# The gate's low part made one panel sooner, and the rotary key copied in two steps, in a four-layer decoder trunk

## The chip, the cores and the metric

The kernel runs on one core of a Trainium2 chip. The metric is the device time of one execution in microseconds (us). Before the change three runs gave 1369.12, 1369.91 and 1370.74 us, so the median is 1369.91 us.

Five engines work side by side: TensorE (PE in the rows, PEld for its weight loads), VectorE (DVE), ScalarE (ACT), GpSimd (POOL) and SyncE (SP), which issues the DMAs. They meet only at semaphores.

## The reference, cut to what matters

A hidden state of 272 tokens (16 meta tokens and 256 of the sequence) by 1024 channels goes through four layers. Each has a mixer and a gated MLP, and each of the two is followed by a layer norm. The mixers are of three kinds: forgetting attention (layers one and four), sliding-window attention (layer two) and multi-head latent attention (layer three). All is float32.

The change touches two places. In forgetting attention a small projection gives one forget gate for each head and token:

```python
proj = h @ w_in
q, k, v, fg = jnp.split(proj, [hd, 2 * hd, 3 * hd], axis=-1)
log_f = jax.nn.log_sigmoid((fg + b_f).astype(jnp.float32))
c = jnp.cumsum(log_f, axis=1)
```

In latent attention each of the 16 heads has 64 key rows of its own, and 32 rotary rows that all heads share:

```python
k_rope = apply_rope(kr[:, :, None, :], cos, sin)
kf = jnp.concatenate([k_nope, jnp.broadcast_to(k_rope, (B, L, MLA_HEADS, MLA_ROPE))], axis=-1)
```

## The kernel before

**Float32 in three products.** TensorE multiplies rounded float32 here, so each operand is split into a high part (the rounded value) and a low part (what rounding left). A product is made of three matmuls: high by high, high by low and low by high. Weights come by DMA in units of 128 by 1024 into a ring of four slots (`raw`); ScalarE writes `w_hi` (line 814) and VectorE writes `w_lo` (line 1233, the helper `tt`, which many other operations of VectorE share). A panel is 128 output channels, or 24 matmuls of 272 columns; it accumulates in one bank of `ps`.

**Order.** Each engine's program is written out by hand in the order in which it runs, and an engine that waits holds up all that stands behind it. No scheduler moves anything.

**Layer one, values and gate.** The first stage makes eight panels of values (`m` = 0 to 7). VectorE takes each panel from its bank (line 1433) and, ahead of each take, makes the `w_lo` of the unit three further on. The gate's weights come with the block of constants; ScalarE writes `gate_hi` (line 964) when it is at panel 1, and VectorE writes `gate_lo` from it (`before_v`). TensorE makes the gate's 24 matmuls (lines 612 to 614, 16 output rows) between panels 2 and 3, once `gate_split` says that `gate_lo` is there.

**Layer three, the shared rotary rows.** VectorE computes the rotated key into rows 0 to 31 of `scores` (`rope_key_rows`). GpSimd copies these rows into partitions 64 to 95 of `keys` for all 16 heads, by four copies of four heads each (line 1194). The buffer `scores` is needed again for the first masked scores, so TensorE may not start the first score before all copies are done (`rope_key`). In the same stretch VectorE rotates two groups of queries (`rope_r`: one multiply in SBUF, one multiply that reads PSUM, four adds into `queries`, all on line 1233). ScalarE's `take_r` for the next group waits for them, and later panels wait for `take_r`.

**The loop over pairs of heads.** For each of eight pairs, TensorE makes the scores of two heads (`score`, line 493), VectorE masks them (`mask_scores`, line 1293, which tells by `masked`), ScalarE takes exponentials (line 864), VectorE scales them (`normalise`: a reciprocal on line 1308 and three multiplications by it on line 1311). TensorE computes the next pair's query and key panels behind the scores; VectorE's `take_k` puts the key panel into `keys` with the line 1233 operation `keys<-ps,h`. The masking of a pair stands ahead of its `normalise`, and `take_k` stands between the `normalise` of its two heads.

Of the kernel before, what the change touches and what calls it, by code (L numbers as in the profile page):

```python
# [34 lines left out]
T = SEQ + N_META  # L35
# [5 lines left out]
HEADS = 16  # L41
# [137 lines left out]
def build_program(nc, x, weights, consts, out):  # L179
    with ExitStack() as ctx:  # L180
        def sb(name, shape, dt=F32):
            return ctx.enter_context(nc.sbuf_tensor(name, shape, dt))

        def sem(name):
            return ctx.enter_context(nc.semaphore(name))
# [24 lines left out]
        scores = sb("scores", [P, 2, SW])  # L210
# [42 lines left out]
        taken, scored, masked = sem("taken"), sem("scored"), sem("masked")  # L253
# [7 lines left out]
        swapped, roped, rope_key = sem("swapped"), sem("roped"), sem("rope_key")  # L261
# [95 lines left out]
        def _(pe):  # L357
# [108 lines left out]
            def from_latent(first):  # L466
                return lambda k: (hid_hi[:, LAT + first + k, :], hid_lo[:, LAT + first + k, :])
# [121 lines left out]
            for a, kind in enumerate(KINDS):  # L589
# [103 lines left out]
                else:  # L693
# [33 lines left out]
                    def swap_rope(r):  # L727
                        pe.wait_ge(bank_free, pr + r + 1)
                        swap(y[:, 2 + r % 2, :])
# [36 lines left out]
                    for m in range(PAIRS + 1):  # L766
                        p = pq + 2 + 2 * m
                        if m == 1:
                            pe.wait_ge(rope_key, 1)
                            pe.wait_ge(vt_copied, 6)  # L770
                        if m:
                            pe.wait_ge(roped, base + 2 + (m - 1) // 2)
                            pe.wait_ge(q_taken, m)
                            pe.wait_ge(bank_free, p)
                            score(a, kind, 2 * m - 2)
                            score(a, kind, 2 * m - 1)
                        if m < PAIRS:
                            panel(sq, uq, pq, 0, 2 + 2 * m, from_latent(0), None, 0)
                            panel(sq, uq, pq, 0, 3 + 2 * m, from_latent(QT), None, 0)
                        else:  # L780
                            lead_o(a, kind, range(0, 5))
                            mix(a, kind, m - 3)
                        if m in (1, 4):
                            swap_rope(2 + m // 4)
                        if m >= 2:
                            turn(a, 2 * m - 4)
                            turn(a, 2 * m - 3)
                        if 3 <= m < PAIRS:
                            mix(a, kind, m - 3)
# [379 lines left out]
        @block.gpsimd  # L1169
        def _(pool):  # L1170
            own = Own(pool, pool_own)
            pool.memset(dec[:].bitcast(F32), 0.0).then_inc(init_done, 1)
            pool.memset(eps[:, 0:1], LN_EPS).then_inc(init_done, 1)
            pool.memset(eps[:, 1:2], RMS_EPS).then_inc(init_done, 1)
            pool.memset(eps[:, 3:4], RMS_EPS * SCALE["mla"] ** -2).then_inc(init_done, 1)
            for buf, value in ((stats, 1.0), (v_tok, 0.0), (probs_t, 0.0), (probs, 0.0)):
                pool.memset(buf[:], value).then_inc(init_done, 1)

            def norm(n, stage):

                pool.wait_ge(mean_copied, n + 1)
                pool.wait_ge(squared, 8 * n + 8)
                for k in range(CENTER_DVE, DC):
                    pool.tensor_tensor(h[:, k, :], h[:, k, :], mean, ALU.subtract).then_inc(centered, 1)  # L1184

            pool.wait_ge(init_done, INITS)
            pool.wait_ge(const_landed, 16)
            for a, kind in enumerate(KINDS):
                if kind == "mla":

                    pool.wait_ge(affine_done, 8 * 2 * a)
                    pool.wait_ge(key_roped, 1)
                    for j in range(4):
                        ins = pool.tensor_copy(keys[64:96, 4 * j:4 * j + 4, :],
                                               scores[0:32, 0, 0:T].unsqueeze(1).broadcast_to([32, 4, T]))
                    ins.then_inc(rope_key, 1)
                    pool.wait_ge(rope_key, 1)
                norm(2 * a, "o")
                pu = LAYERS[a]["up"][2]

                def gate(k, slot, hi, lo):

                    pool.wait_ge(bank_free, k * 2 + (pu + 2 - 2 * FC * a))
                    pool.wait_ge(silu_done, k + 1)
                    if not (isinstance(k, int) and k == 0):
                        pool.wait_ge(hid_ready, k)
                    pool.tensor_tensor(gated[:], y[:, 2 * slot, :], y[:, 2 * slot + 1, :],  # L1207
                                       ALU.mult).then_inc(gate_mul, 1)
                    pool.wait_ge(hid_hi_done, k + 1)
                    pool.tensor_tensor(lo, gated[:], hi.bitcast(F32), ALU.subtract).then_inc(hid_ready, 1)  # L1210

                def gate_turn(least):
                    def turn(i):
                        for n in range(2):
                            if least or n:
                                k = (i * 2 + (n - 1), least + n - 1)
                                gate(i * 2 + (FC * a + n - 1), (n + 1) % 2, hidden(0, k), hidden(1, k))
                    return turn

                turns(pool, 1, gate_turn(0))  # L1220
                turns(pool, SPLIT, gate_turn(2), first=1)
                turns(pool, FC // 2, gate_turn(2 * SPLIT), first=SPLIT)
                gate(FC * a + FC - 1, 1, hidden(0, FC - 1), hidden(1, FC - 1))
                norm(2 * a + 1, "down")
# [3 lines left out]
        def _(dve):  # L1228
# [159 lines left out]
            for a, kind in enumerate(KINDS):  # L1388
                if kind == "fox":
# [45 lines left out]
                    def before_v(i, j):  # L1435

                        m = i * 4 + j
                        if m == 2 and a == 0:
                            dve.wait_ge(const_landed, 16)
                            dve.wait_ge(gate_hi_done, 1)  # L1440
                            tt(gate_lo[:], c("gate_w"), gate_hi[:].bitcast(F32), ALU.subtract).then_inc(gate_split, 1)
                        if m == 4:
                            if a == 0:
                                dve.wait_ge(const_landed, 16)
                                dve.wait_ge(init_done, INITS)
                                own.link(dve.tensor_scalar(neg_sinks[:], c("sinks"), -1.0, None, ALU.mult))
                            decay_guard()
                        if m == 5:
                            decay_quotient()
                        if m == 6:  # L1450
                            decay_steps()
# [330 lines left out]
```

## Time and profile before

| what | value |
|---|---|
| median of three runs | 1369.91 us |
| the profiled execution, its own time | 1368.07 us |
| its span, first to last instruction | 1366.3 us |
| mean granted TensorE clock | 0.993 |
| TensorE busy | 1322.5 us (97%) |
| VectorE busy | 937.2 us (69%) |
| ScalarE busy | 817.7 us (60%) |
| GpSimd busy | 233.0 us (17%) |

The profiled execution took 1.8 us more than its span, and it was 1.84 us faster than the median. The rows below are from this one execution, and times in them count from the span's start.

### The profile page before, as it was taken

The numbers are of one execution on the slowest core, as the hardware profiler recorded it, in microseconds if no ns is written. First come the engines' busy times: TensorE is split into PE (matmuls) and PEld (weight loads), VectorE is DVE, ScalarE is ACT, GpSimd is POOL, SyncE is SP. The second block draws the span as 40 slices with busy tenths as digits, with TensorE's granted clock in tenths as the row PEclk, the third lists the DMA queues.
The fourth block names the chain that finished last, engine by engine and source line by source line (L and its number), as shares of the span: only waits on it lengthen the run. The fifth ranks groups of instructions, "written<-read, shape, count | busy, mean of one in ns | idle before, by whom it ended". The sixth has DMA issues, their size and how long they took to land.

```text
span 1366.3 us, 30063 instructions
## 1 busy us (share of the span) xinstructions
PE 1322.5 (97%) x10437; PEld 1260.8 (92%) x10437; DVE 937.2 (69%) x1865; ACT 817.7 (60%) x1649; POOL 233.0 (17%) x216
## 2 busy tenths in 40 slices
PE   7999999999999999999998999999999999999997
PEld 6888999999987999999987799999999888999996
DVE  3765777765697777775678677776566666777764
ACT  4555676654566676664576667665456655766644
POOL 1000034330000034430010003443000000244400
PEclk9999999999999999999999999999999999999999
DMA  6432355556431355556432135555644233455572
GB/s 256 126 109 77 125 180 184 175 184 196 128 109 47 124 166 188 172 169 205 148 124 77 32 124 170 186 182 170 199 140 154 94 107 126 125 187 187 189 217 81
DMA packets 56724, 202.81 MB, mean 148 GB/s; under 512 B 6208, under 2 KB 8256, under 8 KB 56512
## 3 DMA queue, kind: packets, MB, share of 16 engines
q1 hardware_dynamic: 56640, 201.68, 46.5%
q8 instruction: 54, 0.88, 0.3%
q14 instruction: 30, 0.25, 0.1%
HBM read 200.61 MB, written 1.05 MB: 148 GB/s over the span
## 4 chain that ended last, share of the span: by engine, by line
PE 84%; DVE 8%; ACT 5%; issue 2%; DMA 1%; DVEq 0%; ACTq 0%; SPq 0%
PE ps L379 23%; PE ps L383 23%; PE ps L382 22%; PE ps L528 3%; DVE w_lo L1233 2%; PE ps L546 2%; PE ps L511 1%; PE ps L418 1%; ACT probs L864 1%; PE ps L424 1%; PE ps L421 1%; PE ps L493 1%; ACT w_hi L814 1%; DMA raw<-in_weights 1%; ACT L916 1%
## 5 line engine op out<-in xcount | busy, mean ns | idle before, releaser
L1233 DVE TENSOR_TENSOR w_lo<-raw,w_hi 128x1024 fp32r<-128x1024 f32 x377 | 461.0, 1225 | 236.8 <-ACT w_hi L814 235.1
L379 PE MATMUL ps<-h_hi,w_hi 128*128 128x272 f32 (+1 forms) x1752 | 509.3, 291 | 1.9 <-DVE q_rope L1481 1.0
L383 PE MATMUL ps<-h_hi,w_lo 128*128 128x272 f32 (+1 forms) x1752 | 505.1, 288 | 0.0
L382 PE MATMUL ps<-h_lo,w_hi 128*128 128x272 f32 (+1 forms) x1752 | 501.2, 286 | 0.0
L814 ACT ACTIVATE w_hi<-raw 128x1024 fp32r<-128x1024 f32 x377 | 395.7, 1051 | 168.2 <-PE ps L379 158.5
L379 PEld LDWEIGHTS ps<-h_hi,w_hi 128*128 128x128 f32 x1752 | 329.1, 188 | 8.7 <-issue 5.4
L382 PEld LDWEIGHTS ps<-h_lo,w_hi 128*128 128x128 f32 x1752 | 330.0, 188 | 0.3
L383 PEld LDWEIGHTS ps<-h_hi,w_lo 128*128 128x128 f32 x1752 | 329.3, 188 | 0.0
L379 PE MATMUL ps<-hid_hi,w_hi 128*128 128x272 f32 (+2 forms) x660 | 191.4, 290 | 1.0 <-ACT y L1069 1.0
L382 PE MATMUL ps<-hid_lo,w_hi 128*128 128x272 f32 (+2 forms) x660 | 189.4, 287 | 0.0
L383 PE MATMUL ps<-hid_hi,w_lo 128*128 128x272 f32 (+2 forms) x660 | 189.3, 287 | 0.0
L1207 POOL TENSOR_TENSOR gated<-y 128x272 f32<-128x272 f32 x88 | 134.7, 1530 | 276.8 <-DVE y L1636 262.2
L1184 POOL TENSOR_TENSOR h<-h,y 128x272 f32<-128x272 f32 x24 | 17.9, 773 | 747.3 <-ACT y L913 747.3
L1157 ACT ACTIVATE y<-ps,cst 128x272 f32<-128x272 f32 x176 | 100.3, 570 | 66.9 <-PE ps L383 62.2
L379 PEld LDWEIGHTS ps<-hid_hi,w_hi 128*128 128x128 f32 x660 | 125.2, 190 | 1.8 <-ACT y L1069 1.4
L382 PEld LDWEIGHTS ps<-hid_lo,w_hi 128*128 128x128 f32 x660 | 125.1, 190 | 0.4
L383 PEld LDWEIGHTS ps<-hid_hi,w_lo 128*128 128x128 f32 x660 | 125.2, 190 | 0.0
L1634 DVE SCALAR_TENSOR_TENSOR y<-ps,cst,y 128x271 f32<-128x271 f32 x176 | 87.4, 497 | 32.4 <-ACT y L1157 26.3
L864 ACT ACTIVATE probs<-scores,stats 16x16 f32<-16x16 f32 (+2 forms) x192 | 76.9, 401 | 49.6 <-DVE stats L1293 49.6
L1636 DVE SCALAR_TENSOR_TENSOR y<-ps,cst,y 128x270 f32<-128x270 f32 x176 | 87.8, 499 | 26.8 <-DVE y L1634 26.8
L382 PE MATMUL ps<-hid,w_hi 128*128 128x272 f32 (+1 forms) x288 | 82.0, 285 | 0.0
L383 PE MATMUL ps<-hid,w_lo 128*128 128x272 f32 (+1 forms) x288 | 82.0, 285 | 0.0
(179 smaller groups left out, 1745.6 us busy)
## 6 DMA issues: line engine op xcount, KB each, us to landing
raw<-in_weights SPq DMA_DIRECT2D x377, 512.0 KB, 3.8
cst<-in_consts SPq DMA_DIRECT2D x1, 1795.5 KB, 11.7
h<-in_x SPq DMA_DIRECT2D x2, 544.0 KB, 5.3
out<-h SPq DMA_DIRECT2D x8, 128.0 KB, 1.8
```

Of the source, the lines that this page charges most:

```text
L379: m = pe.matmul(b, whi, xhi, start=n == 0, stop=False)
L382: pe.matmul(b, whi, xlo, start=False, stop=False)
L383: m = pe.matmul(b, wlo, xhi, start=False, stop=n == len(tiles) - 1)
L528: return pe.transpose(b[0:keys_n, col:col + q], pr[0:q, c0:c0 + keys_n], ident[0:q, 0:q])
L546: ins = pe.matmul(ps[HD * s:HD * s + HD, 6, lo:T], v_tok[:, t, col:col + HD], probs_t[:, s, c0:c0 + T - lo], start=n == 0, stop=n == 2)
L814: act.activation(w_hi[slot][:], raw[slot][:], ACT.Copy).then_inc(hi_ready, 1)
L864: ins = act.activation(probs[0:r, hn % 4, PCOL[ch]:PCOL[ch] + hi], scores[0:r, s, SCOL[ch]:SCOL[ch + 1]], ACT.Exp, scale=-1.0, bias=stats[ ...
L1157: act.activation(y[:, j, :], bank(pu + j), ACT.Identity, scale=col(2), bias=col(3)).then_inc(conv_begun, 1)
L1207: pool.tensor_tensor(gated[:], y[:, 2 * slot, :], y[:, 2 * slot + 1, :], ALU.mult).then_inc(gate_mul, 1)
L1233: return dve.tensor_tensor(out_, a_, b_, op)
L1634: own.link(dve.scalar_tensor_tensor(yj[:, 1:T], b[:, 0:T - 1], col(1), yj[:, 1:T], ALU.mult, ALU.add))
L1636: dve.scalar_tensor_tensor(yj[:, 2:T], b[:, 0:T - 2], col(0), yj[:, 2:T], ALU.mult, ALU.add).then_inc(bank_free, 1)
```

## The change

It has two parts.

In layer one VectorE makes `gate_lo` ahead of taking value panel 1, and no longer ahead of taking panel 2. The operation and its waits are the same.

In layer three GpSimd makes only the first of the four copies at once, for heads 0 to 3. It then waits until the first pair of heads has been masked, and makes the three others, whose source is now head 0's rows in `keys`, since `scores` has been overwritten by then. TensorE waits for the first copy alone ahead of the first two pairs' scores, and for one copy more ahead of each second pair after that.

```diff
                     for m in range(PAIRS + 1):
                         p = pq + 2 + 2 * m
                         if m == 1:
-                            pe.wait_ge(rope_key, 1)
                             pe.wait_ge(vt_copied, 6)
+                        if m:
+                            pe.wait_ge(rope_key, (m - 1) // 2 + 1)
...
                     pool.wait_ge(key_roped, 1)
-                    for j in range(4):
-                        ins = pool.tensor_copy(keys[64:96, 4 * j:4 * j + 4, :],
-                                               scores[0:32, 0, 0:T].unsqueeze(1).broadcast_to([32, 4, T]))
-                    ins.then_inc(rope_key, 1)
+                    pool.tensor_copy(keys[64:96, 0:4, :],
+                                     scores[0:32, 0, 0:T].unsqueeze(1).broadcast_to([32, 4, T])).then_inc(rope_key, 1)
                     pool.wait_ge(rope_key, 1)
+                    pool.wait_ge(masked, HEADS * a + 2)
+                    for j in range(1, 4):
+                        pool.tensor_copy(keys[64:96, 4 * j:4 * j + 4, :],
+                                         keys[64:96, 0, :].unsqueeze(1).broadcast_to([32, 4, T])).then_inc(rope_key, 1)
+                    pool.wait_ge(rope_key, 4)
...
                         m = i * 4 + j
-                        if m == 2 and a == 0:
+                        if m == 1 and a == 0:
                             dve.wait_ge(const_landed, 16)
                             dve.wait_ge(gate_hi_done, 1)
                             tt(gate_lo[:], c("gate_w"), gate_hi[:].bitcast(F32), ALU.subtract).then_inc(gate_split, 1)
```

VectorE's queue in layer one, from the third preloaded unit on, stood like this before (`q_rope<-ps` takes a value panel; lines of the kernel before):

```order
L1233 TENSOR_TENSOR w_lo<-raw,w_hi 128x1024 x3
L1433 COPY q_rope<-ps 128x272
L1233 TENSOR_TENSOR w_lo<-raw,w_hi 128x1024
L1433 COPY q_rope<-ps 128x272
L1233 TENSOR_TENSOR w_lo<-raw,w_hi 128x1024
L1233 TENSOR_TENSOR gate_lo<-cst,gate_hi 128x256
L1433 COPY q_rope<-ps 128x272
```

And so it stands now (lines of the changed kernel, four further on):

```order
L1237 TENSOR_TENSOR w_lo<-raw,w_hi 128x1024 x3
L1437 COPY q_rope<-ps 128x272
L1237 TENSOR_TENSOR w_lo<-raw,w_hi 128x1024
L1237 TENSOR_TENSOR gate_lo<-cst,gate_hi 128x256
L1437 COPY q_rope<-ps 128x272
L1237 TENSOR_TENSOR w_lo<-raw,w_hi 128x1024
L1437 COPY q_rope<-ps 128x272
```

`gate_lo` has passed one `w_lo` and one take; those two now stand behind it, and all from the third take on is in its old place.

GpSimd's queue in layer three, between two layer norms (`h<-h,y`), with the semaphores it waits for, stood like this before:

```order
L1184 TENSOR_TENSOR h<-h,y 128x272 x2
L1194 COPY keys<-scores 32x1088 [waits key_roped,affine_done]
L1194 COPY keys<-scores 32x1088 x3
L1184 TENSOR_TENSOR h<-h,y 128x272 [waits squared,mean_copied,rope_key]
L1184 TENSOR_TENSOR h<-h,y 128x272 x2
```

And now:

```order
L1185 TENSOR_TENSOR h<-h,y 128x272 x2
L1194 COPY keys<-scores 32x1088 [waits key_roped,affine_done]
L1199 COPY keys<-keys 32x1088 [waits masked,rope_key]
L1199 COPY keys<-keys 32x1088 x2
L1185 TENSOR_TENSOR h<-h,y 128x272 [waits squared,mean_copied,rope_key]
L1185 TENSOR_TENSOR h<-h,y 128x272 x2
```

The number of copies is the same; three of them have moved behind the masking of the first pair, with nothing else of GpSimd's queue behind them until the layer norm.

## Rows read from the trace of the kernel before

**Rows 1.** Waits of TensorE, 0 to 120 us (total us, times, longest).

```profile
PE ps L612 <- DVE gate_lo L1233: 2.1, 1, 2.1
...
PE ps L505 <- DVE keys L1461: 0.7, 1, 0.7
```

**Rows 2.** Timeline of VectorE, layer one's values (start us, duration us, line, operation).

```profile
17.83 1.23 DVE L1233 TENSOR_TENSOR w_lo<-raw,w_hi 128x1024 fp32r<-128x1024 f32 x1 [3.95 <-ACT w_hi L814]
18.97 0.43 DVE L1433 COPY q_rope<-ps 128x272 f32<-128x272 f32 x1
19.32 1.22 DVE L1233 TENSOR_TENSOR w_lo<-raw,w_hi 128x1024 fp32r<-128x1024 f32 x1
20.45 0.42 DVE L1233 TENSOR_TENSOR gate_lo<-cst,gate_hi 128x256 fp32r<-128x256 f32 x1
```

**Rows 3.** Timeline of ScalarE, same stretch.

```profile
17.70 0.40 ACT L964 ACTIVATE gate_hi<-cst 128x256 fp32r<-128x256 f32 x1
```

**Rows 4.** Timeline of TensorE around the gate, in layers one and four.

```profile
18.53 0.28 PE L383 MATMUL ps<-h_hi,w_lo 128*128 128x272 f32 x1
20.93 0.30 PE L612 MATMUL ps<-h_hi,gate_hi 128*16 128x272 f32 x1 [2.11 <-DVE gate_lo L1233]
...
25.30 0.43 PE L379 MATMUL ps<-h_hi,w_hi 128*128 128x272 f32 x1
...
1027.10 0.29 PE L612 MATMUL ps<-h_hi,gate_hi 128*16 128x272 f32 x1
...
1030.08 0.29 PE L379 MATMUL ps<-h_hi,w_hi 128*128 128x272 f32 x1
```

**Rows 5.** Windows: length, busy us by engine, granted clock, DMA.

```profile
22.34:25.75 3.41, 3.41 (x18) 2.45 (x16) 0.00 (x0) 0.00 (x0) 0.00 (x0) 0.52 0.45 143
739.00:782.00 43.00, 42.18 (x331) 33.46 (x329) 31.53 (x131) 28.43 (x112) 0.00 (x0) 1.00 0.13 39
```

**Rows 6.** Instructions on the tile keys: GpSimd's copies (ns min/median/max).

```profile
L1194 POOL COPY keys<-scores x4: 1298/1302/1985, 704.3 to 708.7; 32x1088 f32<-32x1088 f32 x4
```

**Rows 7.** Groups of VectorE, two stretches (busy us, mean ns).

```profile
L1233 DVE TENSOR_TENSOR queries<-y 32x272 f32<-32x272 f32 x4 | 3.8, 940 | 0.1
...
L1233 DVE TENSOR_TENSOR y<-y,cst 128x272 f32<-128x272 f32 x1 | 1.3, 1330 | 0.0
L1233 DVE TENSOR_TENSOR y<-ps,cst 128x272 f32<-128x272 f32 x1 | 0.4, 428 | 0.0
...
L1233 DVE TENSOR_TENSOR queries<-y 32x272 f32<-32x272 f32 x4 | 1.7, 434 | 0.1
L1233 DVE TENSOR_TENSOR y<-y,cst 128x272 f32<-128x272 f32 x1 | 0.4, 444 | 0.0
```

**Rows 8.** Waits of TensorE, 700 to 735 us.

```profile
PE ps L493 <- DVE keys L1233: 4.2, 3, 1.9
PE ps L379 <- ACT y L1069: 1.0, 2, 0.7
```

**Rows 9.** Timeline of TensorE, layer three.

```profile
711.81 0.62 PE L718 MATMUL ps<-y,cst 128*128 128x272 f32 x2
```

**Rows 10.** Timeline of VectorE, first pair of heads in layer three.

```profile
714.20 0.43 DVE L1233 TENSOR_TENSOR y<-ps,cst 128x272 f32<-128x272 f32 x1
...
716.48 2.36 DVE L1233 TENSOR_TENSOR w_lo<-raw,w_hi 128x1024 fp32r<-128x1024 f32 x2
718.76 0.88 DVE L1233 TENSOR_TENSOR keys<-ps,h 64x272 f32<-64x272 f32 x2
...
723.45 0.69 DVE L1311 TENSOR_SCALAR probs<-probs,rinv 16x16 f32<-16x16 f32 x3
725.25 0.89 DVE L1233 TENSOR_TENSOR keys<-ps,h 64x272 f32<-64x272 f32 x2 [1.10 <-PE ps L383]
...
729.72 0.22 DVE L1293 CUSTOM_DVE_ANT_0 scores<-ps,cst,q_scale 16x16 f32<-16x16 f32 x1
```

**Rows 11.** Groups of VectorE by shape, whole span.

```profile
L1311 DVE TENSOR_SCALAR probs<-probs,rinv 128x272 f32<-128x272 f32 x64 | 22.0, 343 | 0.0
```

## Prediction

> **What bounds the kernel now.** I read the profile's front page first: TensorE is busy 97% of the span, so time can only come out of the few places where it waits or runs slowly. The next view was therefore what TensorE waits for. In the first 120 us one wait is of note apart from the start: 2.1 us for `gate_lo`; the next is 0.7 us [rows 1]. In layer three, from 700 to 735 us, the scores wait three times for `keys`, 4.2 us in all, and panels wait 1.0 us for ScalarE's `y` [rows 8]. From 739 to 782 us TensorE is busy 42.18 of 43.0 us [rows 5], so the loop over pairs is bound by VectorE only at its start.
>
> Then the timelines around both places, for what stands in front. In layer one VectorE works without a break from 17.83 us: a `w_lo`, a take, a `w_lo`, and only then `gate_lo` at 20.45 [rows 2]. TensorE's last panel matmul began at 18.53 and the gate's first at 20.93 [rows 4]. In layer three GpSimd's four copies run from 704.3 us on [rows 6], and VectorE's operations beside them are long: four adds into `queries` took 940 ns each and one `y` 1330 ns, where the same ones took 434 and 444 ns when GpSimd was idle. The `y` that reads PSUM took 428 ns, undisturbed [rows 7].
>
> **The gate, step by step.** `gate_lo` moves into the place of the take at 18.97 [rows 2]. Its source `gate_hi` was finished at 18.10 [rows 3], so it starts there. From its start to the gate's first matmul it took 20.93 - 20.45 = 0.48 us, so that matmul comes at 19.45, **1.48 us sooner**. More than 2.11 us is not to be had, since then TensorE itself is not ready [rows 4].
>
> Behind `gate_lo` now stand a take and a `w_lo`, each 0.35 us later (20.45 + 0.42 less the overlap that all these rows show). The take frees a bank that TensorE wants three panels on; the `w_lo` is of a unit that it wants two panels after the gate, and the gate alone is 3 us of work. Both cost nothing; without that cover, 0.35 us. The next DMA is issued 0.35 us later for the same reason and its weights are wanted later still. The third take ends where it did, so nothing else moves.
>
> **The clock behind the gate.** After the wait the gate's 24 matmuls took 25.30 - 20.93 = 4.37 us. The same 24 in layer four, with no wait ahead, took 1030.08 - 1027.10 = 2.98 us [rows 4]. From 22.34 to 25.75 the granted clock was 0.52, the lower of its two levels (1.2 and 2.4 GHz) [rows 5]. TensorE had just sat idle for 2.11 us. With 0.63 us of idle left I expect the clock to stay up: **1.39 us**. The bounds are 0, if the shorter wait still makes it fall, and 1.39.
>
> Do these 2.87 us reach the end? After the gate's wait TensorE meets none over 0.7 us in the first 120 us [rows 1], and what ScalarE and VectorE do there (the values' copies, the gate's logarithm, the splits) follows TensorE's panels or each other, so all moves together. I book nothing lost.
>
> **The key copies: what they free.** The first copy stays, and with it the long `y`. The three others no longer hold the four adds of the first rotation: 4 x (940 - 434) = 2.0 us [rows 7]. Not all of that arrives. The second rotation's PSUM multiply ran at 714.20 but needs the swap of TensorE, which ran 711.81 to 712.43 [rows 9], so it can come 1.7 us sooner at most. From there two `w_lo` follow, and then `keys` at 718.76 [rows 10], which also needs its panel; that panel's matmuls waited 0.7 us for ScalarE's `y` [rows 8], which comes with the rotation. I take **1.5 us** sooner for the first pair's scores and masks; bounds 0.7 and 1.7.
>
> **What they cost in the new place.** The three copies now start when the first pair is masked, and just then VectorE scales the first head (three multiplications, 0.69 us together, from 723.45 to 724.14) [rows 10]. No row shows such a multiplication beside a GpSimd copy. The bounds: nothing, as with the PSUM `y` (428 against 433 in quiet); or as with the adds, where one that met a whole copy took 1.23 us in place of 0.43, a loss of 0.80. The multiplication reads one tensor, but 272 elements take 343 ns [rows 11], less than the 434 ns of an add of the same length, so it draws on SBUF faster than one element at a time. By that it is nearer to the adds, and I take 0.80 for each of three: 2.4 us. The first head's scaling then ends at 724.14 - 1.5 + 2.4 = 725.04. In the trace `keys` followed at 725.25, after a wait of 1.10 us for TensorE's panel [rows 10]. That wait now takes up most of the loss: `keys` at 725.05, **0.2 us** sooner. From there to the second pair's masks at 729.72 [rows 10] VectorE works without a break, GpSimd is done, and the 0.2 us is what goes on.
>
> Ends: with no loss, `keys` waits for its panel only and comes 1.5 us sooner; with each multiplication held for a full 1.30 us copy [rows 6], 3.9 us, it comes at 726.5, 1.3 us later than now.
>
> The Trainium skill bears on this very point. Its page "SBUF — State Buffer", section "Who interferes with whom", says that VectorE and GpSimd share a second pair of SBUF ports, that a VectorE instruction with two SBUF inputs contends with a GpSimd instruction that reads SBUF, and that a `tensor_scalar` in a two-port mode contends as well, the later one being blocked for the whole instruction. The trace agrees on the first (940 against 434 ns) [rows 7]; no run here shows the second. By that rule the second part is worth the 0.2 us above, and without it 1.5 us.
>
> TensorE's extra waits for a copy ahead of later scores are met long before: the copies end near 725 us, and the third pair's scores come behind the second pair's masks at 729.72 [rows 10]. Each is one more semaphore in TensorE's queue; I book nothing.
>
> **The sum.** 1.48 + 1.39 + 0.2 = 3.07 us off the profiled execution's 1368.07 us gives 1365.0. That execution was 1.84 us faster than the median of the runs, so against the median I forecast 1369.91 - 3.07 = **1366.8 us**.
>
> **Rivals.**
> 1. *The scaling is not held by the copies.* For it: no row shows it held, and the PSUM `y` was not. Against: the 343 ns. Then 1.48 + 1.39 + 1.5 = 4.4 us, 1365.5 us.
> 2. *The slow stretch behind the gate was not there to be saved, or stays.* The trace is one execution; in others the idle time may have met the clock differently, and 0.63 us of idle remain. Then 1.48 + 0.2 = 1.7 us, 1368.2 us. The other low stretches show that this is not rare: the mean granted clock was 0.993, not 1.
> 3. *The copies hold VectorE for longer, and the kernel gets slower.* The first copy, which met a `w_lo`, took 1.985 us [rows 6]. With that for each of three, the first head's scaling ends at 724.14 - 1.5 + 5.96 = 728.6, so `keys` comes 3.35 us later, and less the gate's 2.87 the kernel loses 0.5 us: 1370.4 us. It decides from some 1.8 us a copy. Against it: the three copies that met short operations took 1.30.
> 4. *The gate part does nothing*, since TensorE then meets another wait in the same place. Against it: `gate_hi` and the units are there [rows 3], and I find no other semaphore ahead of the gate. Then 1369.7 us.
>
> **How the numbers follow.** The forecast gets 0.42, the rivals 0.17, 0.30, 0.06 and 0.05. The runs before spread from 0.8 us below to 0.8 above their median, so a measurement can tell about 0.2%, 2.7 us, from no change. The forecast lies 3.1 us below, only just past that: I give it two chances in three to read as faster. Rival 1 reads faster nearly always, rival 2 and rival 4 as the same, rival 3 as the same or slower. That gives 0.48 faster, 0.48 the same, 0.04 slower. The range goes from below rival 1 to above rival 2, with the runs' spread: 1364.8 to 1368.9; outside it are rivals 3 and 4 and the tails of the two.
>
> **What would show it.** In the changed kernel's profile: `gate_lo` near 19.0 us and TensorE's wait for it near 0.6 us; no low clock behind it and the gate's matmuls in about 3.0 us; in layer three the adds into `queries` near 434 ns in both rotations; GpSimd's three copies just behind the first pair's masks; the first head's three multiplications stretched from 0.69 to about 3 us. I am wrong on the clock if the gate still takes over 4 us, wrong on the copies if the three multiplications stay at 0.7 us (then the time is lower), and wrong on the whole if a new wait of TensorE stands in front of the gate or of the second pair's scores.

## The result, and the profile after

The changed kernel took 1362.67 us in the median of eight runs (1361.59 to 1363.95); the kernel before, beside it, 1370.39 us (eight runs, 1364.61 to 1372.41). The ratio is 0.9948 with a 95% interval of 0.9935 to 0.9961. So the kernel is faster by about 7 us, where 3.1 were forecast; 1362.7 us lies 4.1 us under the predicted value and 2.1 us under the range.

The profiled execution of the changed kernel took 1363.50 us (span 1361.7 us, mean granted clock 0.995), 4.57 us less than the one of before. VectorE's line numbers below are four further on than in the kernel before; GpSimd's three later copies have a line of their own (1199).

First the gate. Timeline of VectorE in the changed kernel:

```profile
18.01 1.23 DVE L1237 TENSOR_TENSOR w_lo<-raw,w_hi 128x1024 fp32r<-128x1024 f32 x1 [3.96 <-ACT w_hi L815]
19.15 0.42 DVE L1237 TENSOR_TENSOR gate_lo<-cst,gate_hi 128x256 fp32r<-128x256 f32 x1
19.48 0.43 DVE L1437 COPY q_rope<-ps 128x272 f32<-128x272 f32 x1
```

And the timeline of TensorE, with the gate's first matmul and the first one behind the gate:

```profile
19.62 0.30 PE L612 MATMUL ps<-h_hi,gate_hi 128*16 128x272 f32 x1 [0.64 <-DVE gate_lo L1237]
...
22.63 0.29 PE L379 MATMUL ps<-h_hi,w_hi 128*128 128x272 f32 x1
```

TensorE waits 0.64 us where it waited 2.11 [rows 4], 1.47 us less. The gate takes 22.63 - 19.62 = 3.01 us where it took 4.37. Both are as forecast (1.48 us, and 3.0 us).

Then the key copies. Instructions on the tile `keys` in the changed kernel (ns min/median/max, first and last start):

```profile
L1199 POOL COPY keys<-keys x3: 1087/1103/1357, 718.3 to 720.4; 32x1088 f32<-32x1088 f32 x3
L1194 POOL COPY keys<-scores x1: 1985/1985/1985, 701.2 to 701.2; 32x1088 f32<-32x1088 f32 x1
```

Groups of VectorE, 700 to 712 us and then 718.5 to 720.9 us (busy us, mean ns):

```profile
L1237 DVE TENSOR_TENSOR queries<-y 32x272 f32<-32x272 f32 x8 | 3.5, 434 | 0.2
...
L1315 DVE TENSOR_SCALAR probs<-probs,rinv 128x144 f32<-128x144 f32 x1 | 1.2, 1196 | 0.0
L1315 DVE TENSOR_SCALAR probs<-probs,rinv 16x16 f32<-16x16 f32 x1 | 0.6, 604 | 0.0
...
L1315 DVE TENSOR_SCALAR probs<-probs,rinv 128x272 f32<-128x272 f32 x1 | 0.3, 335 | 0.0
```

All eight adds into `queries` now take 434 ns. Two of the first head's three scalings are held by the copies (0.60 and 1.20 us). In the kernel before, groups of VectorE by shape, whole span, these two were:

```profile
L1311 DVE TENSOR_SCALAR probs<-probs,rinv 128x144 f32<-128x144 f32 x64 | 17.7, 277 | 0.0
L1311 DVE TENSOR_SCALAR probs<-probs,rinv 16x16 f32<-16x16 f32 x64 | 14.3, 223 | 2.3
```

The third, which is the longest in quiet, is not: it keeps its time, and the copy beside it is the one that took 1.36 us where the two before it took 1.09 and 1.10. Timeline of VectorE at the first two pairs:

```profile
714.00 0.89 DVE L1237 TENSOR_TENSOR keys<-ps,h 64x272 f32<-64x272 f32 x2
...
718.80 1.98 DVE L1315 TENSOR_SCALAR probs<-probs,rinv 16x16 f32<-16x16 f32 x3
720.71 0.88 DVE L1237 TENSOR_TENSOR keys<-ps,h 64x272 f32<-64x272 f32 x2
...
725.17 0.22 DVE L1297 CUSTOM_DVE_ANT_0 scores<-ps,cst,q_scale 16x16 f32<-16x16 f32 x1
```

The scalings take 1.98 us in place of 0.69 [rows 10], a loss of 1.29 us where the prediction had 2.4. The first keys come 4.76 us sooner than before (714.00 against 718.76), the second ones 4.54, the second pair's masks 4.55. Some 3.1 us of it were there already at the first copy (704.3 in [rows 6], 701.2 now). The rest, 1.5 us, is what the copies gave in this pair of profiles, where 0.2 were forecast. Yet TensorE does not wait less. Its waits from 700 to 735 us:

```profile
PE ps L493 <- DVE keys L1237: 2.9, 2, 1.9
PE ps L493 <- POOL keys L1199: 2.3, 1, 2.3
PE ps L379 <- ACT y L1070: 0.2, 1, 0.2
```

That is 5.4 us; before it was 4.2 + 1.0 = 5.2 us [rows 8]. The 2.3 us stand ahead of the second pair's scores, at 721.84. The view names the copies, whose last one ends there (720.38 + 1.36), but these scores need the first copy alone; what they need and get just then is the `keys` of 720.71, behind the held scalings.

What did change is the clock. Windows over the low stretches of the kernel before (length, busy us by engine, granted clock, DMA), besides the one behind the gate [rows 5]:

```profile
722.00:725.40 3.40, 3.40 (x16) 3.34 (x15) 1.93 (x11) 2.71 (x13) 0.00 (x0) 0.50 0.55 206
735.60:739.00 3.40, 3.40 (x15) 3.17 (x14) 2.83 (x16) 2.11 (x9) 0.00 (x0) 0.50 0.42 145
783.40:786.80 3.40, 2.95 (x18) 2.16 (x17) 0.00 (x0) 0.40 (x2) 0.00 (x0) 0.50 0.00 0
```

And of the changed kernel, where these two and one at the very end of the span are the only ones:

```profile
731.00:734.40 3.40, 3.40 (x16) 3.17 (x15) 2.83 (x16) 2.03 (x9) 0.00 (x0) 0.50 0.48 139
778.80:782.20 3.40, 3.07 (x18) 2.26 (x17) 0.00 (x0) 0.28 (x1) 0.00 (x0) 0.50 0.00 0
```

0.50 is the lower of the two levels, 1.2 of 2.4 GHz. In this pair of profiles the changed kernel has lost not one such stretch but two: the one behind the gate, and the one at 722 us, which fell on the panel that the second pair's keys waited 1.10 us for [rows 10]. The prediction had taken that wait as given. A second trace of the changed kernel, further below (`after_again`), has its low stretches elsewhere.

### The profile page after: what moved, and what is told of

It is laid out like the page before. It is cut to its first block, busy times and chain, and to the rows that moved or that the text cites. A ratio compares the mean times of both kernels' runs of the same rounds, so it can differ in the third digit from the quotient of the medians.

```text
span 1361.7 us, 30064 instructions
## 1 busy us (share of the span) xinstructions
PE 1317.3 (97%) x10437; PEld 1256.4 (92%) x10437; DVE 936.2 (69%) x1865; ACT 816.8 (60%) x1649; POOL 232.7 (17%) x216
## 4 chain that ended last, share of the span: by engine, by line
PE 81%; DVE 8%; ACT 6%; issue 3%; DMA 1%; POOL 1%; ACTq 0%; DVEq 0%; POOLq 0%; SPq 0%
PE ps L379 22%; PE ps L383 21%; PE ps L382 21%; PE ps L528 3%; DVE w_lo L1237 2%; PE ps L546 2%; PE ps L511 2%; ACT probs L865 1%; PE ps L418 1%; ACT w_hi L815 1%; PE ps L424 1%; PE ps L421 1%; DMA raw<-in_weights 1%; POOL gated L1211 1%; PE ps L493 1%
```

## The experiments

The kernel before ran again beside every group of runs; the mean over these 76 executions (clock 0.990 to 0.998, mean 0.9918) is 1369.67 us. In them 0.001 of mean clock goes with 1.03 us (slope of a straight line through the 76).

Two theories were set against each other. The **clock theory** says that idle time of TensorE brings a low clock some microseconds later, and that what the change gained beyond its waits is low stretches that no longer come. The rival is the **wait theory**: the gate's and the key copies' waits alone carry the gain, with the copies worth 1.5 us in place of 0.2.

### One part at a time

`gate_alone` is the kernel before with the gate's part of the change only:

```diff
-                        if m == 2 and a == 0:
+                        if m == 1 and a == 0:
```

> Only the gate's low part is moved; the key copies stay as before. The two profiled executions put the gate's share at 2.9 us (1.5 us of wait and 1.4 us of slow clock behind it). Theory 1 (the shares of the two profiles are the whole effect, and the rest of the measured 7 us is chance in the runs before): 2.5 to 3.2 us faster than before in the same rounds. Theory 2 (the runs before lose time to the low clock in more places than the profiled one did, and the shorter waits spare it there): more than 3.5 us faster, with a higher mean granted clock than the runs before.

Measured: 1366.72 us (12 runs), ratio 0.9985 (0.9971 to 0.9999). Mean clock 0.9927. In its trace the gate takes 2.99 us, and low stretches are left at 718.9, 732.6 and 780.4 us.

`keys_alone` has only the split copies, the gate as before.

> Only the key copies are split; the gate's low part stays as before. By the two profiles this is worth 1.5 us. Theory 1 (those shares are all): 1.2 to 1.8 us faster. Theory 2 (the clock in the loop over pairs): 3 us or more, since the waits at the loop's start are shorter and the low clock behind them goes in most executions, not in one. My forecast of 0.2 us would show as no difference.

Measured: 1366.02 us (12 runs), ratio 0.9975 (0.9963 to 0.9988), mean clock 0.9939. Its scalings are held as in the changed kernel (0.60 and 1.20 us). TensorE around the gate, in its timeline:

```profile
20.79 0.30 PE L612 MATMUL ps<-h_hi,gate_hi 128*16 128x272 f32 x1 [2.08 <-DVE gate_lo L1237]
...
23.78 0.28 PE L379 MATMUL ps<-h_hi,w_hi 128*128 128x272 f32 x1
```

The wait of 2.08 us is there, and the gate takes 2.99 us: in this execution the low stretch did not come. So the wait makes it likely and does not bring it every time: of the four traces here with this wait unfilled (the first one of before, `before_again`, this one and `before_loop_filled`) three have it.

Against the mean of the kernel before beside them, 1369.58 us, the gate's half gains 2.4 us between the means and the copies' half 3.7, with 95% intervals of about 1.2 and 0.9 to either side. The gate's half is near the 2.87 us that were forecast for it. The copies' half is far above its 0.2, and above the 1.5 of the pair of profiles too; 3 us or more is what was expected if low clock in layer three goes as well.

`keys_at_once` is the changed kernel without GpSimd's wait for the masks, so that the three copies start at once, from `keys`:

```diff
                     pool.wait_ge(rope_key, 1)
-                    pool.wait_ge(masked, HEADS * a + 2)
```

> The changed kernel without the wait for the first pair's masking: the three further copies follow the first directly, as before, and only TensorE's wait is for one copy. If the gain of the key part comes from moving the copies away from the rotation's adds, the adds take 940 ns again on average and the key part is lost: 1.5 us slower than the changed kernel (or 3 us or more by the clock theory). If it comes from TensorE's shorter wait for the copies, nothing is lost.

Measured: 1366.85 us (12 runs), ratio 0.9979 (0.9963 to 0.9994). Groups of VectorE in its trace, 700 to 708 us:

```profile
L1236 DVE TENSOR_TENSOR queries<-y 32x272 f32<-32x272 f32 x4 | 3.8, 940 | 0.1
```

The first head's scalings in VectorE's timeline:

```profile
720.16 0.69 DVE L1314 TENSOR_SCALAR probs<-probs,rinv 16x16 f32<-16x16 f32 x3
```

The adds are held again for 940 ns, the scalings are not, and the time is that of `gate_alone`. So the copies' place is what the second part works by; neither their other source nor TensorE's wait for one copy at a time does anything that shows.

### The kernel before once more

> The kernel before, once more, with a profile of its own: a ratio of 1. Theory 1 expects the low clock at the same places as in the first profile (behind the gate, at the first and third score of layer three, and near 783 us). Theory 2 expects it in other or more places, with the time longer by about 1.4 us for each further one, and executions that spread over several us in step with their mean granted clock.

Measured: 1370.24 us (12 runs), ratio 1.0005 (0.9991 to 1.0019). Windows over the low stretches of its trace:

```profile
21.40:24.80 3.40, 3.40 (x17) 2.15 (x15) 0.00 (x0) 0.00 (x0) 0.00 (x0) 0.50 0.75 225
721.10:724.50 3.40, 3.40 (x14) 3.03 (x14) 2.40 (x16) 1.30 (x6) 0.00 (x0) 0.50 0.88 296
734.80:741.60 6.80, 6.79 (x27) 5.79 (x28) 4.75 (x21) 4.26 (x16) 0.00 (x0) 0.50 0.25 80
786.00:792.80 6.80, 5.83 (x31) 5.03 (x30) 3.00 (x4) 3.42 (x5) 0.00 (x0) 0.50 0.12 19
```

The same four places, two of them twice as long: 20.4 us of low clock where the first trace had 13.6, and 1370.70 us against 1368.07.

### Idle time filled, waits left as they are

`before_filled` is the kernel before with matmuls that nothing reads, into a part of PSUM that nothing uses, just ahead of three waits: the gate's, and those for the scores of the first and the third pair. Nothing else is changed.

```diff
+            def fill(n, b, lhs, rhs):
+                for _ in range(n):
+                    pe.matmul(ps[:, b, T:512], lhs, rhs, start=True, stop=True)
...
+                            if a == 0:
+                                fill(16, 7, h_hi[:, 0, 0:P], h_hi[:, 0, 0:512 - T])
...
+                        if m in (1, 3):
+                            fill(14, 6, hid_hi[:, LAT, 0:P], hid_hi[:, LAT, 0:512 - T])
```

> The kernel before, with three of TensorE's waits filled by matmuls that nothing reads: 16 ahead of the gate's wait, 14 each ahead of the first and third pair's scores of layer three. The waits' ends stay where they are, so the work is not sooner. Clock theory (the part of the gain that the two profiles don't show is low clock that idle TensorE brings on): the mean granted clock rises from 0.992 to 0.995 or more, and the time falls by 2.5 to 4 us with a narrower spread. Rival (only the ends of the waits count, the clock follows and costs nothing more): no change, or up to 0.5 us slower.

Measured: 1364.04 us (1362.71 to 1365.15, 5 runs), ratio 0.9953 (0.9939 to 0.9966), clock 0.996 to 0.998. The gate in its timeline of TensorE:

```profile
18.84 1.96 PE L480 MATMUL ps<-h_hi 128*128 128x240 f32 x16
21.09 0.30 PE L618 MATMUL ps<-h_hi,gate_hi 128*16 128x272 f32 x1 [0.29 <-DVE gate_lo L1241]
...
24.05 0.29 PE L379 MATMUL ps<-h_hi,w_hi 128*128 128x272 f32 x1
```

The gate starts no sooner than before (21.09 against 20.93 [rows 4]): the wait is as long and only filled. But it takes 2.96 us in place of 4.37, no low stretch is left before the span's end, and the kernel is 5.7 us faster than the mean of before (6.4 us against the nine executions beside it), more than the 2.5 to 4 us expected. This shows the clock theory's first half: it is the idle time, not what is waited for, that costs these 5.7 us.

`before_loop_filled` has the same without the 16 ahead of the gate.

> The kernel before with 14 matmuls that nothing reads ahead of the scores of the first and the third pair in the latent layer, and none ahead of the gate. The clock theory (TensorE's idle time ahead of the scores brings low clock some microseconds later, and without that idle time it doesn't) expects no low clock from 718 to 790 us, and in its place one of about 3.4 us behind the gate in those executions that show it there, so a mean clock of 0.994 to 0.996 and 1364.5 to 1366 us: slower than before_filled by the 1.4 us of one low stretch, faster than before by 4 to 5 us. The rival, that only the waits' own length counts and the fillers gained in some other way, expects no link between the place of the fillers and the place of the low clock, and a time within 1 us of before or equal to before_filled.

Measured: 1365.70 us (12 runs), ratio 0.9975 (0.9963 to 0.9986), clock 0.994 to 0.998. In its trace the low stretch behind the gate is back (21.2 to 24.6 us), from 718 to 745 us the clock is 1.00, and from 782.4 to 789.2 it is low, where none was expected. So the fillers act where they stand. Those ahead of the two scores gain 3.7 us against the mean of before beside them (1365.93 against 1369.61 us, some 1.2 to either side): so much did low clock in layer three cost. The gate's are worth 1.7 us more between the medians of the two groups of runs.

`after_filled` is the changed kernel with 8 and 14 fillers ahead of the two scores.

> The changed kernel with 8 and 14 matmuls that nothing reads ahead of the scores of the first and the third pair. With the clock held up in both, what is left between this run and before_filled (1364.0 us) is the waits alone: 1.48 us at the gate and 1.5 us at the key copies, by the profiles. So the clock theory expects a mean clock of 0.996 to 0.998 and 1360.5 to 1361.5 us, 3 us under before_filled. If the key copies were worth only the 0.2 us of the prediction, it would be 1.7 us under before_filled, 1362.3 us. If the clock were not what the change gained beside its waits, the fillers would gain nothing here: 1362.7 to 1364.2 us.

Measured: 1364.54 us (1361.06 to 1368.39, 12 runs), ratio 0.9966 (0.9952 to 0.9979): a miss. The clock was not held; it went from 0.991 to 0.998, and the time with it. The profiled execution shows where it fell, at the latent layer's output projection. TensorE's timeline:

```profile
777.51 0.39 PE L398 MATMUL ps<-hid_hi,w_hi 128*128 128x272 f32 x1 [1.94 <-DVE hid_lo L1243]
...
780.63 0.59 PE L398 MATMUL ps<-hid_hi,w_hi 128*128 128x272 f32 x1 [0.96 <-DVE hid_lo L1243]
781.03 0.43 PE L401 MATMUL ps<-hid_lo,w_hi 128*128 128x272 f32 x1
```

From 779.1 to 785.9 us the clock is low, behind the first of two waits that no filler covered, and through the second. `before_filled` had both waits there too, and no low clock in its trace: once more likely, not certain.

### Prices of the held scalings and of the gate's remaining wait

`keys_on_scored` releases the three copies by the first score in place of the masks, so that they run beside the masks and not beside the scalings:

```diff
-                    pool.wait_ge(masked, HEADS * a + 2)
+                    pool.wait_ge(scored, HEADS * a + 1)
```

> The changed kernel, with the three further copies released by the first head's scores and not by the first pair's masks, so that they run beside the masks, whose one SBUF input was not disturbed by copies. If the 1.3 us by which the copies stretch the first head's scaling are on the path, this is about 0.9 us faster than the changed kernel, and the three scalings take 0.7 to 1.1 us in place of 2.0. If TensorE's panel ends that wait anyway, it is the same.

Measured: 1364.21 us (5 runs), ratio 0.9956 (0.9942 to 0.9969), clock 0.992 to 0.994. In its trace the copies run from 716.28 to 719.45, the masks take as long as before, and only the first scaling is held. VectorE's timeline:

```profile
714.01 0.89 DVE L1237 TENSOR_TENSOR keys<-ps,h 64x272 f32<-64x272 f32 x2
...
718.83 1.11 DVE L1315 TENSOR_SCALAR probs<-probs,rinv 16x16 f32<-16x16 f32 x3
719.87 0.88 DVE L1237 TENSOR_TENSOR keys<-ps,h 64x272 f32<-64x272 f32 x2
```

With the first keys where the changed kernel has them, the second ones come 0.84 us sooner. This is what the scalings' loss is worth on the path, nearly all of 1.98 - 1.11 = 0.87 us. TensorE's wait for the second pair's scores falls with it, from 2.33 to 1.48 us, and the view now names VectorE's `keys`. In the time of five runs these 0.84 us can't be seen beside the clock.

`gate_two_sooner` makes `gate_hi` on ScalarE and `gate_lo` on VectorE one panel sooner still.

> The changed kernel, with both parts of the gate's weights made one panel sooner still (high part on ScalarE, low part on VectorE, ahead of the first take). TensorE's wait for the gate's low part, 0.6 us, should go: 0.6 us faster than the changed kernel. If the first take or a weight split is held up by the landing of the constants, TensorE waits there and nothing is won.

Measured: 1361.96 us (5 runs), ratio 0.9945 (0.993 to 0.9959). In its trace TensorE goes from the panel into the gate with no wait. The kernel lies 1.4 us under `after_again`, which ran beside it, between the means, with 1.4 to either side; 0.6 was expected.

`after_again`, the changed kernel once more beside these:

> The changed kernel once more, with its own profile. Clock theory: mean granted clock 0.994 to 0.995 in nearly all executions, none below 0.992, and no low clock at the gate or at the first score; 6 to 8 us faster than the runs before. If the first result's 7 us was chance in the runs before, this gives 4.5 us.

Measured: 1364.16 us (1363.88 to 1364.31, 5 runs), ratio 0.9953 (0.994 to 0.9967), clock 0.994 in all five. Over its 13 executions the changed kernel's mean is then 1363.29 us at a mean clock of 0.9944. Windows over the low stretches of its trace, besides the one at the end, and TensorE's timeline at the second pair's scores:

```profile
693.90:697.30 3.40, 3.40 (x17) 3.40 (x16) 2.35 (x3) 2.38 (x3) 0.00 (x0) 0.51 0.76 243
724.70:731.50 6.80, 6.80 (x29) 5.57 (x28) 5.93 (x24) 3.29 (x15) 0.00 (x0) 0.51 0.00 0
```

```profile
723.88 3.24 PE L493 MATMUL ps<-keys,queries 96*16 96x16 f32 x12 [2.33 <-POOL keys L1199]
```

None stands behind the gate, as expected. But a stretch of 6.8 us stands behind the second pair's wait, near where the first trace had lost one, and one of 3.4 us comes at 693.9, where TensorE had not waited for more than 0.6 us at a time since 640 us. So low clock can come without a wait of some 2 us ahead of it, too. The two traces of the changed kernel have 6.8 and 10.2 us of low clock ahead of the end, the two of before 13.6 and 20.4.

`gate_two_sooner_filled` adds to `gate_two_sooner` the fillers of `after_filled`, and 14 ahead of the output projection's wait.

> The changed kernel with both parts of the gate's weights made one panel sooner still, the fillers of after_filled, and 14 more ahead of the latent layer's output projection where it waits for its last input. gate_two_sooner alone took 0.6 us less wait at the gate. The clock theory expects a mean clock of 0.997 or above and 1359.5 to 1360.5 us, under all other kernels. If the third place of fillers delays a needed matmul, it is 1 us over after_filled in place of under it.

Measured: 1360.73 us (1359.36 to 1361.78, 5 runs), ratio 0.9944 (0.9931 to 0.9958), the lowest of all kernels here; clock 0.995 to 0.998, in the trace 0.998. The output projection in TensorE's timeline:

```profile
774.63 1.84 PE L480 MATMUL ps<-hid_hi 128*128 128x240 f32 x14
776.64 0.39 PE L398 MATMUL ps<-hid_hi,w_hi 128*128 128x272 f32 x1 [0.18 <-DVE hid_lo L1245]
```

### The two parts crossed, with the clock held up

Four kernels with fillers at each place that has a long wait: 16 at the gate (only where `gate_lo` is late), 14 ahead of the third pair's scores and 14 ahead of the output projection. Ahead of the first pair's scores there are 14 in the two kernels with the copies as before and 8 in the two with split copies, where the wait is shorter (1.07 us in the changed kernel's trace, 1.76 in that of before). `before_held` has neither part of the change, `gate_held` and `keys_held` one each, `both_held` both.

> The kernel before with matmuls that nothing reads ahead of all four waits: the gate, the first and the third score of the latent layer, and its output projection. The clock theory expects no low clock in the span but its end, a mean clock of 0.997 or 0.998 in every run and 1363 to 1364 us.

> The gate's low part a panel sooner, key copies as before, clock held up as in before_held (no fillers ahead of the gate, where only 0.6 us of wait is left). The clock theory expects 1.5 us under before_held, the wait alone; the prediction's 1.39 us for the clock behind the gate is gone here. If the gate part gains more by itself than its wait, it is 2.5 to 3 us under.

> The split key copies with the gate as before, clock held up as in before_held. By the profile of keys_alone the first two pairs come 1.5 us sooner after 1.3 us of held scalings: 1.5 us under before_held. By the prediction's pricing (three scalings held for 0.80 us each) it is 0.2 us under; without any held scaling it would be 1.5 us, too, since the second pair's keys then wait for their panel.

> The changed kernel with the clock held up as in before_held. The clock theory with the profile's prices expects 1.5 + 1.5 = 3.0 us under before_held, 1360.5 us at a mean clock of 0.997 to 0.998. With the prediction's 0.2 us for the copies it would be 1.7 us under. If more than 4 us separate the two, the change gains in a third place that isn't found yet.

Measured, five runs each (ratios to before 0.9956, 0.9943, 0.9956, 0.9948, each with an interval of about 0.0014 to either side):

| kernel | median us | mean us | clock of the runs |
|---|---|---|---|
| before_held | 1363.15 | 1363.35 | 0.997 to 0.998 |
| gate_held | 1361.80 | 1361.83 | 0.997 to 0.998 |
| keys_held | 1363.82 | 1363.66 | 0.994 to 0.998 |
| both_held | 1362.39 | 1362.47 | 0.994 to 0.997 |

The 3.0 us that were expected between `before_held` and `both_held` did not come: 0.9 us, with 1.7 to either side. With the clock held, the gate's part is worth 1.5 us between the means (95%: 0.4 to 2.6), which is its wait. The split copies gain nothing that shows: 0.3 us slower between the means, with 1.4 to either side. But with them the clock is not held in every run; the three runs of `keys_held` at 0.997 or 0.998 have a mean of 1362.92 us, 0.4 under `before_held`. VectorE's timeline in `before_held`:

```profile
716.89 0.88 DVE L1243 TENSOR_TENSOR keys<-ps,h 64x272 f32<-64x272 f32 x2
...
721.58 0.69 DVE L1321 TENSOR_SCALAR probs<-probs,rinv 16x16 f32<-16x16 f32 x3
722.20 0.88 DVE L1243 TENSOR_TENSOR keys<-ps,h 64x272 f32<-64x272 f32 x2
...
730.08 0.88 DVE L1243 TENSOR_TENSOR keys<-ps,h 64x272 f32<-64x272 f32 x2
```

And in `keys_held`:

```profile
715.74 0.89 DVE L1247 TENSOR_TENSOR keys<-ps,h 64x272 f32<-64x272 f32 x2
...
720.55 1.97 DVE L1325 TENSOR_SCALAR probs<-probs,rinv 16x16 f32<-16x16 f32 x3
722.45 0.88 DVE L1247 TENSOR_TENSOR keys<-ps,h 64x272 f32<-64x272 f32 x2
...
730.06 0.88 DVE L1247 TENSOR_TENSOR keys<-ps,h 64x272 f32<-64x272 f32 x2
```

GpSimd's first copy began at 702.45 in the one and at 702.96 in the other. Counted from there, the split brings the first keys 14.44 - 12.78 = 1.66 us sooner, the second 19.75 - 19.49 = 0.26 us, the third 27.63 - 27.10 = 0.53 us. And in `before_held` the second keys wait for no panel: their 1.10 us of before [rows 10] was the low stretch at 722 us. What the split leaves is a wait of its own, and low clock with it. In `both_held`, TensorE's timeline at the second pair's scores:

```profile
721.81 2.61 PE L497 MATMUL ps<-keys,queries 96*16 96x16 f32 x9 [2.33 <-POOL keys L1207]
```

And the window over the low clock around it:

```profile
721.40:728.20 6.80, 6.39 (x25) 5.41 (x26) 6.07 (x27) 1.86 (x8) 0.30 (x1) 0.50 0.00 0
```

The fillers stand ahead of the first and the third pair's scores, as chosen by the kernel before; the split moved the idle time to the second's, where none stand.

## Why the prediction was wrong

**The gate's wait: right.** 1.48 us forecast; 1.47 us in the pair of profiles, 1.5 us between the means of `before_held` and `gate_held`.

**The clock: the step that failed.** The sum has one term for the clock, 1.39 us for the low stretch behind the gate. For the low stretches in layer three it has nothing, and gives no reason, though rival 2 names them. The gate's term is borne out as far as it goes: the gate took 3.01 us, and 4.37 us before, and the gate's part alone gained 2.4 us, 1.5 of wait and 0.9 by its mean clock (0.9927 against 0.9918, at 1.03 us for 0.001). With the stretch in three of four traces, 1.39 was the most and not the mean.

What the sum lacks shows in the other half. The copies alone, with the gate's wait as before, gained 3.7 us where 0.2 were forecast. With the clock held up, they were worth 0.3 to 0.5 us of work by the traces and nothing that the times show. The mean clock of `keys_alone`, 0.9939, accounts for 2.2 us more. And the fillers of `before_loop_filled` show that low clock in layer three cost 3.7 us, though they do no work that is needed.

For the whole change: the mean clock of before is 0.9918 and that of the changed kernel 0.9944. By the 1.03 us for 0.001, this is 2.7 us, where 1.39 were booked. From the other side: between the means of before (1369.67) and of the changed kernel (1363.29) lie 6.4 us, and the waits are worth 2.0 (1.5 for the gate and 0.5 for the keys), or 2.4 if the 10 runs of `before_filled` and `before_held` (mean 1363.68) are held against the six of `after_filled` and `both_held` at 0.996 or more (1361.27). That leaves 4.0 to 4.4 us for the clock. Between the two estimates 1.3 to 1.7 us stay open, and by the halves they lie with the copies (3.7 against 0.5 and 2.2). It would fit that low stretches around the loop's first pairs cost more than the average one; no run shows it by itself.

The Trainium skill's page "TensorE: Matmul & The Clock Gate", section "The HAM clock gate", says of a kernel's first matmuls that how many of them run slowly differs from run to run. Within a kernel these runs show the like: mean clocks of 0.990 to 0.998 over 76 executions of before, and one trace with the gate's wait and no low clock behind it. The prediction held this against itself only downwards, in rival 2. The other direction, that such stretches elsewhere can go as well, had no rival, though it named them.

**What the copies free: nearly right.** 1.5 us forecast, with 1.7 as the most; 1.66 measured at the first keys.

**What they cost: mis-sized, and so was its cover.** Two scalings are held, and not three, for 1.29 us together in place of 2.4. They were to be absorbed mostly by the 1.10 us of wait for TensorE's panel. But that wait was itself made by the low clock at 722 us; with the clock up it isn't there. The two errors cancel, by luck: with the clock up the second keys come 0.26 us sooner where 0.2 were forecast, and the third 0.53. So the 1.5 us that the pair of profiles shows for the copies are up to half a microsecond of work and about one of clock. Rival 1 forecast the same 1.5 us from scalings that are not held; they are held, so the number came out for another reason.

By the page "SBUF — State Buffer" of the Trainium skill, section "Who interferes with whom", a `tensor_scalar` in a two-port mode contends with GpSimd. That second part of its rule no run had shown; now 128x144 takes 1196 ns beside a copy and 277 ns without, and it agrees. That this multiplication was in such a mode no row shows by itself.

**The base and the sample.** The mean of before is 0.2 us under the median that the forecast was made against, and the eight runs of the result lie under the mean of all 13 (1362.7 against 1363.3). That is 0.8 us of the 4.1 by which the forecast missed; 0.3 to 0.7 us are waits, the rest is clock.

**Slips that changed nothing.** The next wait of TensorE behind the gate's 2.1 us in [rows 1] is not 0.7 us: between the two lines stands one of 1.0 us at line 505, at 59.6 us, put down to "issue". And two thirds of the forecast's 0.42 with rival 1's 0.17 make 0.45 for faster, where 0.48 stands.

**Rivals 3 and 4** did not come: the copies took 1.09 to 1.36 us, under the 1.8 from which the kernel would have got slower, and the gate part alone read 0.9985.

**Open.** Why a wait of the same length brings low clock in one execution and none in the next can't be told from these traces. Nor can it be told why the split copies bring less of it: in the pair of profiles TensorE waits as long with them, 5.4 us against 5.2, only at other scores. That it is the place of the waits, and not the shift of all that follows, is not shown. A filled kernel with the split copies and a filler ahead of the second pair's scores wasn't tried.

## What to carry to other kernels

Where TensorE is nearly always busy, price a wait twice: by its length, and by the low clock that may follow it, and look through the whole trace for low stretches before calling one of them the change's own. A wait that another engine shows for a TensorE panel may be low clock in disguise: compare the panel's duration with the same one elsewhere before using the wait as cover. And before comparing two kernels a few microseconds apart, put the granted clock beside each time, or hold it up with matmuls that nothing reads.

## What the runs showed of the hardware

Waits of only 1.8 to 2.1 us in a kernel whose TensorE is 97% busy cost 5.7 us of 1370 by the clock alone, and 44 matmuls that nothing reads (16 + 14 + 14) got them back. And a GpSimd copy of 32x1088 does not hold all that VectorE does beside it: masks that read PSUM, and the PSUM multiply of [rows 7], kept their time, while a 16x16 scaling went from 0.22 to 0.60 us and a 128x144 one from 0.28 to 1.20.
